# Expert weights of a streamed mixture of experts: whole matrices of 2 MB in place of half matrices of 1 MB

## Chip, cores and metric

One core of one Trainium2 chip runs the whole program: two transformer layers of one kind, then two of another, on 512 tokens of width 1024 in float32. The metric is the device time of one execution in microseconds (us), the median of several runs.

## The reference, cut to what matters

The second pair of layers ends each layer with a hierarchical mixture of experts: 32 experts, two chosen for each of 512 tokens, so 1024 rows to compute. The rows of an expert are taken together in blocks:

```python
def expert_block(args):
    xb, e = args
    return (jax.nn.silu(xb @ w_gate[e]) * (xb @ w_up[e])) @ w_down[e]
```

w_gate[e] and w_up[e] are 1024 x 512, w_down[e] is 512 x 1024, each 2 MB. Each row is then scaled by its gate value and added to its token. The two expert layers are called the first and the second stage here.

## The kernel before

Each stage is one call of expert_phase. A router on VectorE finds which experts have rows, and writes a table of blocks. The rows lie in groups of 64 ("halves", class Half). A stage is a walk over steps (class Span, function walk): a step is one expert with one group of 64 rows, or, every fourth step from step 2 on and five times in all, a "wide" step with two groups that use the same weights. Steps 0 and 1 belong to experts 0 and 16, whatever the router says, so their weights can be loaded before the router is done. Steps 0 to 21 are written out; after them comes a loop of 15 rounds of two steps, in which the rounds that the table doesn't need are skipped, and then two last steps and an end.

Weights come as half matrices (class ExpertWeights): a gate or up half is 512 of the 1024 input rows, laid out as 128 partitions with 4 x 512 numbers (8 KB) each; a down half likewise 256 of the 512 rows. There are 12 places of 1 MB in SBUF: for even and odd steps each four for gate and up and two for down. SP issues every load, in the order of its program. In step n (function step under block.sync) it loads for step n:

- the first half of gate and up when step n - 2 has used its own first halves (semaphore first_used, counted once a step by TensorE),
- the second half of gate and up when the up product of step n - 2 is done (up_done),
- the two down halves of step n - 1 when the down product of step n - 3 is done (down_done),
- and then it stores the 64 x 1024 results of step n - 3 (L2743) when VectorE has written them.

GpSimd gathers the token rows of a later step with an indirect DMA (L2791), on a queue of its own. Before the first step SP issues three halves of expert 0, then a store of the router's last row of tokens, and then all other halves of experts 0 and 16.

TensorE, in step n: up part 0 (gate and up products over the first half of the inputs), turning the hidden rows of step n - 1 (L2853), up part 1 (second half), turning the token rows of step n + 1 (L2820), and the down product of step n - 1 (L2870). Each part waits for its own two half matrices (L2831). ScalarE applies silu, VectorE multiplies and scales; both follow TensorE. The turns read every fourth (rows) or every second (hidden) element, since the layout "(p k)" gives a partition neighbouring input rows:

```python
    def features(self, a, k, tiles):
        part, step = divmod(k, tiles)
        return a[:, part * tiles * P + step:(part + 1) * tiles * P:tiles]
```

Of the kernel before, what the change touches and what calls it, by code (L numbers as in the profile page):

```python
# [6 lines left out]
F32 = mybir.dt.float32  # L7
# [7 lines left out]
P = 128  # L15
# [4 lines left out]
KD = D // P  # L20
# [71 lines left out]
class Phase:  # L92
# [5 lines left out]
    def __init__(self, nc, name):  # L98
        self.nc, self.name = nc, name
        self.stack = ExitStack()  # L100
        self.sems = []
# [56 lines left out]
class Weights:  # L158
# [3 lines left out]
    SLOT = 2048  # L162
# [1484 lines left out]
D_EXP = 512  # L1647
TOP_E = 2
HALF = P // 2
# [558 lines left out]
class NormRoute:  # L2208


    VECTORS = 3 * KD

    def __init__(self, nc, ph, G, router, gain, both, squares, rows, features, vector_bank):

        self.nc, self.G, self.router = nc, G, router
# [410 lines left out]
def walk(eng, further, step):  # L2626


    for n in range(FIXED):
        step(n)  # L2630
    more = further()
    with eng.Fori(0, FURTHER) as j:
        with eng.If(more > j):
            for odd in range(2):
                step(FIXED + odd, j)
    for odd in range(2):
        step(FIXED + odd, more, last=(odd == 1))
    step(FIXED + 2, more, end=True)
    return more


UP_SLOTS, DOWN_SLOTS = 4, 2
PLACES = UP_SLOTS + DOWN_SLOTS
KU = KD // 2
KDN = D_EXP // P // DOWN_SLOTS


class ExpertWeights:

    def __init__(self, nc, ctx, i, G):
        self.i, self.d = i, G["d"]
        self.ranked_by = ctx.enter_context(nc.sbuf_tensor(f"expert{i}_ranked_by", [P, 2 * P + TT * EXPERTS], F32))
        self.raw = ctx.enter_context(nc.sbuf_tensor(f"expert{i}_w_raw", [P, 2 * PLACES, Weights.SLOT], F32))
        self.loaded = [nc.alloc_semaphore(f"expert{i}_w_loaded{r}") for r in range(2 * PLACES)]

    def place(self, parity, r):

        return UP_SLOTS * parity + r if r < UP_SLOTS else 2 * UP_SLOTS + DOWN_SLOTS * parity + r - UP_SLOTS

    def view(self, parity, r):

        return self.raw[:, self.place(parity, r), :].rearrange("p (k n) -> p k n", k=KU if r < UP_SLOTS else KDN)

    def load(self, sp, r, parity, e):

        name, part = (("moe_w_gate_2", 0), ("moe_w_up_2", 0), ("moe_w_gate_2", 1), ("moe_w_up_2", 1), ("moe_w_down_2", 0), ("moe_w_down_2", 1))[r]
        tiles = KU if r < UP_SLOTS else KDN  # L2670
        k0 = part * tiles * P
        sp.dma_start(self.raw[:, self.place(parity, r), :],
                     self.d[name][self.i, bass.ds(e, 1), k0:k0 + tiles * P, :].rearrange("o (p k) n -> p (o k n)", p=P)
                     ).then_inc(self.loaded[self.place(parity, r)], 16)

    def features(self, a, k, tiles):

        part, step = divmod(k, tiles)
        return a[:, part * tiles * P + step:(part + 1) * tiles * P:tiles]


def expert_phase(nc, i, G, weights, router):
# [4 lines left out]
    UP, DOWN = UP_SLOTS, DOWN_SLOTS  # L2687
    with Phase(nc, f"expert{i}") as ph:
        loaded = weights.loaded
        ph.sems += loaded + [router.rows_stored, router.last_row_stored]  # L2690
        xg = [ph.sb(f"x_rows{s}", [HALF, D]) for s in range(2)]
        xT = ph.sb("x_turned", [P, 2, KD, HALF])
# [8 lines left out]
        rows_loaded = [ph.sem(f"rows_loaded{s}") for s in range(2)]  # L2701
        rows_turned = ph.sem("rows_turned")
        x_copied = ph.sem("x_copied")
        first_used = ph.sem("first_used")
        up_done = ph.sem("up_done")
        silu_done = ph.sem("silu_done")
        hidden_done = ph.sem("hidden_done")
# [7 lines left out]
        ps, ident, d = G["ps"], G["ident"], G["d"]  # L2715
# [14 lines left out]
        @block.sync  # L2730
        def _(sp):
            table = G["block_table"]

            def expert_of(s):
                if s.j is None and s.n < FIRST:
                    return FIRST_EXPERTS[s.n]
                at = slice(s.n, s.n + 1) if s.j is None else bass.ds(s.at(), 1)
                return sp.value_load(table[0:1, at], min_val=0, max_val=EXPERTS - 1)

            def store(s, done=None):  # L2740
                for h in s.halves:
                    sp.wait_ge(y_done, h.at(1) * 2)
                    sp.dma_start(G["y_dram"][bass.ds(h.first_row(), HALF), :], y[:, h.parity, :]).then_inc(done or stored[h.parity], 16)  # L2743

            def step(n, j=None, last=False, end=False):
                this, before = Span(n, j), Span(n - 1, j)
                if n == FIRST:
                    sp.wait_ge(chain.table_set, 1)
                to_up = expert_of(this) if n >= 2 and not end else None
                to_down = expert_of(before) if n >= 3 else None  # L2750
                if to_up is not None:
                    sp.wait_ge(first_used, this.at(-1))
                    for r in range(2):
                        weights.load(sp, r, this.parity, to_up)
                    sp.wait_ge(up_done, before.halves[0].at())
                    for r in range(2, UP):
                        weights.load(sp, r, this.parity, to_up)
                if to_down is not None:
                    sp.wait_ge(down_done, Span(n - 2, j).halves[0].at())
                    for r in range(UP, PLACES):  # L2760
                        weights.load(sp, r, before.parity, to_down)
                if n >= 3:
                    store(Span(n - 3, j))

            first, second = FIRST_EXPERTS
            for r in range(3):
                weights.load(sp, r, 0, first)
            sp.wait_ge(last_row_done, 1)
            sp.dma_start(G["h_dram"][SEQ - P:SEQ, :], router.last_row).then_inc(router.last_row_stored, 16)
            weights.load(sp, 3, 0, first)  # L2770
            for r in range(UP):
                weights.load(sp, r, 1, second)
            for r in range(UP, PLACES):
                weights.load(sp, r, 0, first)
            sp.wait_ge(router.rows_stored, 16 * (TT - 1))
            sp.wait_ge(router.last_row_stored, 16)
            for r in range(UP, PLACES):
                weights.load(sp, r, 1, second)
            more = walk(sp, further(sp), step)
            for n in (FIXED, FIXED + 1):  # L2780
                store(Span(n, more), last_stored)
            sp.wait_ge(last_stored, 32)
# [29 lines left out]
        def _(pe):  # L2812
# [5 lines left out]
            def turn_rows(h):  # L2818
                for k in range(KD):
                    last = nc.tensor.transpose(rows_bank(h)[:, k * HALF:(k + 1) * HALF],  # L2820
                                               weights.features(xg[h.parity], k, KU), ident[0:HALF, 0:HALF])
                last.then_inc(rows_turned, 1)

            def hidden_ready(h):
# [2 lines left out]
                    pe.wait_ge(hidden_copied, h.at(-1))  # L2827

            def up_part(s, part, ready, following):
                for w in range(2):  # L2830
                    pe.wait_ge(loaded[weights.place(s.parity, 2 * part + w)], s.loads())  # L2831
                for h in s.halves:
                    if part == 0:
                        pe.wait_ge(x_copied, h.at(1))
                        if h.n >= 2:
                            pe.wait_ge(hidden_done, h.at(-1))
                    for k in range(KU):
                        kk = KU * part + k
                        for w in range(2):
                            if (h, k, w) == (s.halves[-1], KU - 1, 1):  # L2840
                                for f in following:
                                    ready(f)
                            out = up_bank(h)[HALF * (1 - w):HALF * (2 - w), :]
                            last = nc.tensor.matmul(out, xT[:, h.parity, kk, :], weights.view(s.parity, 2 * part + w)[:, k, :],  # L2844
                                                    start=(kk == 0), stop=(kk == KD - 1))
                    if part == 1:
                        last.then_inc(up_done, 1)
                if part == 0:
                    last.then_inc(first_used, 1)

            def turn_hidden(h):
                for k in range(D_EXP // P):
                    last = nc.tensor.transpose(hidden_bank(h)[:, k * HALF:(k + 1) * HALF],  # L2853
                                               weights.features(hid[:, h.parity, :], k, KDN), ident[0:HALF, 0:HALF])
                last.then_inc(hidden_turned, 1)

            def down(s, h, following):
# [3 lines left out]
                for r in range(DOWN):  # L2861
                    if h.n == s.halves[0].n:
                        pe.wait_ge(loaded[weights.place(s.parity, UP + r)], s.loads())
                    for k in range(KDN):
                        kk = KDN * r + k
                        for c in range(2):
# [1378 lines left out]
```

## Time and profile before

| | |
|---|---|
| median of 3 runs | 3070.44 us (3069.48 to 3073.02) |
| the profiled execution | 3072.22 us, of which the span 3070.4 us |
| TensorE matmul busy | 2767.7 us, 90% of the span |
| VectorE busy | 1666.1 us, 54% |
| SP's load queue | 641.99 MB, 56.4% of 16 engines' span |
| first stage, second stage | about 1633 to 2113 us, and 2523 to 3038 us |

A span is the time from the first to the last instruction. In the rows below PE is TensorE, PEld its weight load, DVE VectorE, ACT ScalarE, POOL GpSimd and SP SyncE; SPq is SP's queue of DMA issues. A matmul's time is that of one instruction, several of which are under way together. L2844 is line 2844 of the kernel.

### The profile page before, as it was taken

Reading aid. Unit: us, or ns where it says so; the run is one execution under the profiler, and the core shown is the slowest. Engines: PE = TensorE matmul, PEld = TensorE weight load, DVE = VectorE, ACT = ScalarE, POOL = GpSimd, SP = SyncE. Lnnn points to the kernel's source line nnn. Section 1 sums busy time; section 2 is a strip of 40 time slices with the busy share of each in tenths; the row PEclk is TensorE's granted clock in tenths of the full one; section 3 lists DMA queues with packets and bytes.
Section 4 is the critical chain, followed back from the end, with each engine's and each line's share of the span. In section 5 each row is a group of like instructions: output and inputs, shape, how many; then the busy total and the mean of one; then the engine's idle time right before and its main releaser. Section 6 shows DMA issues by size and latency. Waiting matters only on the chain. (4 is left out here: it accounts for less than half of the span.)

```text
span 3070.4 us, 35701 instructions
## 1 busy us (share of the span) xinstructions
PE 2767.7 (90%) x13310; PEld 1842.5 (60%) x13310; DVE 1666.1 (54%) x2353; ACT 678.3 (22%) x1198; POOL 413.7 (13%) x259
## 2 busy tenths in 40 slices
PE   9998999999988999978996999985998987999984
PEld 7777788877777888844774343332765773333331
DVE  5576798565575998565885221213478753212113
ACT  1243211021233111046231000002335520000001
POOL 0120112311100113300000000001334101000001
PEclk9999999999989999988997999997999998999997
DMA  5132665314233664236317999998312329999997
GB/s 191 56 138 69 215 226 177 110 69 162 92 116 96 220 212 155 104 124 165 82 62 287 396 411 402 413 406 301 105 60 78 117 100 369 405 405 402 406 420 285
DMA packets 243566, 660.96 MB, mean 215 GB/s; under 512 B 24496, under 2 KB 141212, under 8 KB 190668
## 3 DMA queue, kind: packets, MB, share of 16 engines
q1 hardware_dynamic: 235660, 641.99, 56.4%
q0 software_dynamic: 7744, 16.79, 1.7%
q8 instruction: 104, 1.70, 0.2%
q14 instruction: 58, 0.48, 0.0%
HBM read 615.68 MB, written 52.48 MB: 218 GB/s over the span
## 5 line engine op out<-in xcount | busy, mean ns | idle before, releaser
L2844 PE MATMUL bank<-expert_w_raw,expert_x_turned 128*64 128x512 f32 x2176 | 517.2, 623 | 65.2 <-DMA expert_w_raw<-in_moe_w_up_dram 41.1
L2844 PEld LDWEIGHTS bank<-expert_w_raw,expert_x_turned 128*64 128x64 f32 x2176 | 162.1, 142 | 359.7 <-issue 356.1
L153 PE MATMUL bank<-first_XH,first_w_high 128*128 128x512 f32 (+1 forms) x944 | 369.9, 392 | 0.0
L154 PE MATMUL bank<-first_XL,first_w_high 128*128 128x512 f32 (+1 forms) x944 | 363.3, 385 | 0.0
L155 PE MATMUL bank<-first_XH,first_w_low 128*128 128x512 f32 (+1 forms) x944 | 363.2, 385 | 0.0
L2936 DVE TENSOR_TENSOR expert_hidden<-expert_silu,bank 64x512 f32<-64x512 f32 x68 | 46.2, 680 | 451.3 <-ACT expert_silu L2912 451.0
L233 DVE TENSOR_TENSOR first_w_low<-first_w_raw,first_w_high 128x2048 fp32r<-128x2048 f32 (+2 forms) x94 | 287.2, 3055 | 3.2
L2947 DVE TENSOR_TENSOR expert_y<-bank,expert_y_gain 64x512 f32<-64x512 f32 x136 | 93.6, 688 | 298.0 <-DMA y_rows<-expert_y 166.0
L2870 PE MATMUL bank<-expert_w_raw,expert_hidden_turned 128*64 128x512 f32 x1088 | 246.2, 597 | 1.3 <-ACT expert_hidden_turned L2906 1.3
L153 PEld LDWEIGHTS bank<-first_XH,first_w_high 128*128 128x128 f32 x944 | 179.7, 190 | 44.2 <-issue 9.8
L154 PEld LDWEIGHTS bank<-first_XL,first_w_high 128*128 128x128 f32 x944 | 179.6, 190 | 37.0 <-issue 2.9
L155 PEld LDWEIGHTS bank<-first_XH,first_w_low 128*128 128x128 f32 x944 | 179.4, 190 | 35.0
L231 DVE CAST first_w_high<-first_w_raw 128x2048 fp32r<-128x2048 f32 (+2 forms) x94 | 111.6, 1187 | 161.7 <-PE bank L155 136.6
L2791 POOL DMA_INDIRECT expert_x_rows<-h_rows,slot_token x68 | 66.3, 975 | 786.8 <-PE bank L2820 772.6
L2906 ACT COPY expert_hidden_turned<-bank 128x256 f32<-128x256 f32 x68 | 25.3, 372 | 604.8 <-PE bank L2853 603.7
L2870 PEld LDWEIGHTS bank<-expert_w_raw,expert_hidden_turned 128*64 128x64 f32 x1088 | 73.6, 136 | 128.1 <-issue 123.0
L1472 ACT ACTIVATE ffn_conv<-bank,ffn_taps 128x512 f32<-128x512 f32 x88 | 68.4, 780 | 361.8 <-PE bank L155 361.8
L1577 POOL TENSOR_TENSOR ffn_hidden<-ffn_gate,ffn_conv 128x512 f32<-128x512 f32 x44 | 92.3, 2099 | 378.9 <-DVE ffn_conv L1511 378.9
L153 PE MATMUL bank<-first_w_high,ffn_hidden_high 128*128 128x512 f32 x352 | 139.6, 397 | 1.6 <-DVE first_w_low L233 1.6
L153 PE MATMUL bank<-first_w_high,first_XH 128*128 128x512 f32 x320 | 131.1, 410 | 10.5 <-PEq L119 9.7
L154 PE MATMUL bank<-first_w_low,ffn_hidden_high 128*128 128x512 f32 x352 | 139.2, 395 | 0.0
L155 PE MATMUL bank<-first_w_high,ffn_hidden_low 128*128 128x512 f32 x352 | 139.2, 395 | 0.0
(558 smaller groups left out, 4668.3 us busy)
## 6 DMA issues: line engine op xcount, KB each, us to landing
expert_w_raw<-in_moe_w_gate_dram SPq DMA_DIRECT2D x116, 1024.0 KB, 17.7
expert_w_raw<-in_moe_w_up_dram SPq DMA_DIRECT2D x116, 1024.0 KB, 20.3
expert_w_raw<-in_moe_w_down_dram SPq DMA_DIRECT2D x116, 1024.0 KB, 22.2
ffn_mod_w<-in_ada_w_dram SPq DMA_DIRECT2D x48, 1024.0 KB, 4.9
first_w_raw<-in_w_up_dram SPq DMA_DIRECT2D x88, 512.0 KB, 6.4
first_w_raw<-in_w_down_dram SPq DMA_DIRECT2D x22, 1024.0 KB, 4.8
first_w_raw<-in_w_in_dram SPq DMA_DIRECT2D x20, 1024.0 KB, 5.0
y_rows<-expert_y SPq DMA_DIRECT2D x68, 256.0 KB, 16.7
```

Of the source, the lines that this page charges most:

```text
L153: nc.tensor.matmul(out, rounded(st[0]), rounded(mv[0]), start=start, stop=False)
L154: nc.tensor.matmul(out, rounded(st[0]), rounded(mv[1]), start=False, stop=False)
L155: return nc.tensor.matmul(out, rounded(st[1]), rounded(mv[0]), start=False, stop=stop)
L231: self.nc.vector.tensor_copy(rounded(high), raw).then_inc(self.high, 1)
L233: self.nc.vector.tensor_tensor(rounded(low), raw, high, ALU.subtract).then_inc(self.split, 1)
L1472: nc.scalar.activation(conv[:, i % 6, :], ps[i % BANKS][:, :], ACT.Identity, bias=taps[:, 3, ch:ch + 1], scale=taps[:, 2, ch:ch + 1]).then ...
L1577: nc.gpsimd.tensor_tensor(H[:, j, :], gate[:, j % 2, :], conv[:, (2 * j + 1) % 6, :], ALU.mult).then_inc(glu_done, 1)
L2791: pool.indirect_dma_start(xg[h.parity][:, :], None, G["h_dram"][:, :], bass.IndirectOffsetOnAxis(ap=G["slot_token"][0:HALF, h.row:h.row + ...
L2844: last = nc.tensor.matmul(out, xT[:, h.parity, kk, :], weights.view(s.parity, 2 * part + w)[:, k, :], start=(kk == 0), stop=(kk == KD - 1))
L2870: last = nc.tensor.matmul(down_bank(h)[HALF * c:HALF * (c + 1), :], hT[:, h.parity, kk, :], weights.view(s.parity, UP + r)[:, k, c * BANK: ...
L2936: nc.vector.tensor_tensor(hid[:, h.parity, :], sg[:, h.parity, :], up_bank(h)[0:HALF, :], ALU.mult).then_inc(hidden_done, 1)
L2947: nc.vector.tensor_tensor(y[:, h.parity, c * BANK:(c + 1) * BANK], down_bank(h)[at, :], gain[at, :], ALU.mult).then_inc(y_done, 1)
```

## The change

Each matrix is loaded by one transfer of 2 MB, 16 KB a partition. There are six places of 2 MB in the same room. The semaphore first_used is gone: SP loads gate and up of step n together when the up product of step n - 2 is done. TensorE waits for both whole matrices ahead of up part 0, and for the whole down matrix ahead of the down product. The order of TensorE's instructions and their number stay as they are. The turns read every eighth (rows) or every fourth (hidden) element. Before the first step SP issues one whole matrix (2 MB) instead of three halves ahead of the store of the router's last row.

```diff
-UP_SLOTS, DOWN_SLOTS = 4, 2
+UP_SLOTS, DOWN_SLOTS = 2, 1
-KU = KD // 2
-KDN = D_EXP // P // DOWN_SLOTS
+KDN = D_EXP // P
 class ExpertWeights:
+    SLOT = 2 * Weights.SLOT
...
     def load(self, sp, r, parity, e):
-        name, part = (("moe_w_gate_2", 0), ("moe_w_up_2", 0), ("moe_w_gate_2", 1), ("moe_w_up_2", 1), ("moe_w_down_2", 0), ("moe_w_down_2", 1))[r]
-        tiles = KU if r < UP_SLOTS else KDN
-        k0 = part * tiles * P
+        name = ("moe_w_gate_2", "moe_w_up_2", "moe_w_down_2")[r]
         sp.dma_start(self.raw[:, self.place(parity, r), :],
-                     self.d[name][self.i, bass.ds(e, 1), k0:k0 + tiles * P, :].rearrange("o (p k) n -> p (o k n)", p=P)
+                     self.d[name][self.i, bass.ds(e, 1), :, :].rearrange("o (p k) n -> p (o k n)", p=P)
                      ).then_inc(self.loaded[self.place(parity, r)], 16)
     def features(self, a, k, tiles):
-        part, step = divmod(k, tiles)
-        return a[:, part * tiles * P + step:(part + 1) * tiles * P:tiles]
+        return a[:, k:tiles * P:tiles]
...
                 if to_up is not None:
-                    sp.wait_ge(first_used, this.at(-1))
-                    for r in range(2):
-                        weights.load(sp, r, this.parity, to_up)
                     sp.wait_ge(up_done, before.halves[0].at())
-                    for r in range(2, UP):
+                    for r in range(UP):
                         weights.load(sp, r, this.parity, to_up)
...
             first, second = FIRST_EXPERTS
-            for r in range(3):
-                weights.load(sp, r, 0, first)
+            weights.load(sp, 0, 0, first)
             sp.wait_ge(last_row_done, 1)
             sp.dma_start(G["h_dram"][SEQ - P:SEQ, :], router.last_row).then_inc(router.last_row_stored, 16)
-            weights.load(sp, 3, 0, first)
+            weights.load(sp, 1, 0, first)
...
             def up_part(s, part, ready, following):
-                for w in range(2):
-                    pe.wait_ge(loaded[weights.place(s.parity, 2 * part + w)], s.loads())
+                if part == 0:
+                    for w in range(UP):
+                        pe.wait_ge(loaded[weights.place(s.parity, w)], s.loads())
...
-                if part == 0:
-                    last.then_inc(first_used, 1)
```

## Rows read from the trace of the kernel before

**Rows 1.** DMA issues of the page: count, KB each, median us to landing.

```profile
expert_w_raw<-in_moe_w_gate_dram SPq DMA_DIRECT2D x116, 1024.0 KB, 17.7
```

**Rows 2.** TensorE's waits in total: us, times, longest.

```profile
PE bank L2844 <- DMA expert_w_raw<-in_moe_w_up_dram: 41.1, 23, 4.9
```

**Rows 3.** Windows in the first stage: length, busy by engine, granted clock, DMA share, GB/s.

```profile
1645.00:1657.00 12.00, 1.96 (x16) 1.78 (x16) 10.21 (x25) 2.08 (x3) 4.44 (x4) 0.50 1.01 426
1668.00:1672.00 4.00, 4.00 (x22) 1.45 (x20) 0.00 (x0) 0.00 (x0) 0.00 (x0) 0.99 0.36 65
1700.00:2000.00 300.00, 292.23 (x1414) 116.56 (x1412) 62.15 (x93) 23.19 (x48) 21.67 (x23) 0.99 1.01 407
```

**Rows 4.** Timeline of SP's queue near both stages' starts: start us, us, issue.

```profile
1670.19 0.35 SPq L2672 DMA_DIRECT2D expert_w_raw<-in_moe_w_gate_dram  x1
...
1673.59 0.33 SPq L2672 DMA_DIRECT2D expert_w_raw<-in_moe_w_gate_dram  x1
...
1704.10 0.33 SPq L2672 DMA_DIRECT2D expert_w_raw<-in_moe_w_gate_dram  x1
...
2595.69 0.33 SPq L2672 DMA_DIRECT2D expert_w_raw<-in_moe_w_gate_dram  x1
```

**Rows 5.** Tile expert_w_raw, the one load issued at 1670.19.

```profile
DMA to landing us min/median/max: 4.9/4.9/4.9
```

**Rows 6.** Tile y_rows, the first result store of each stage.

```profile
L2743 SPq DMA_DIRECT2D y_rows<-expert_y x1: 562/562/562, 1689.6 to 1689.6; - x1
...
DMA to landing us min/median/max: 12.8/12.8/12.8
...
L2743 SPq DMA_DIRECT2D y_rows<-expert_y x1: 503/503/503, 2581.2 to 2581.2; - x1
...
DMA to landing us min/median/max: 12.3/12.3/12.3
```

**Rows 7.** Windows early in the program: tokens and first weights, then constants alone.

```profile
6.00:10.00 4.00, 1.68 (x9) 1.28 (x8) 3.12 (x4) 1.17 (x2) 0.00 (x0) 1.00 1.04 417
36.00:42.00 6.00, 6.00 (x28) 4.99 (x27) 5.24 (x6) 0.59 (x1) 0.00 (x0) 1.00 0.99 422
```

**Rows 8.** Tile expert_x_rows: gathers of the first stage, then the first one alone.

```profile
L2791 POOL DMA_INDIRECT expert_x_rows<-h_rows,slot_token x33: 942/942/2046, 1653.5 to 2055.1; - x33
...
DMA to landing us min/median/max: 6.2/7.0/9.7
...
DMA to landing us min/median/max: 9.0/9.0/9.0
```

**Rows 9.** Timeline of TensorE, end of the first stage; idle time before in brackets.

```profile
2059.15 3.65 PE L2844 MATMUL bank<-expert_w_raw,expert_x_turned 128*64 128x512 f32 x16 [1.24 <-DMA expert_w_raw<-in_moe_w_up_dram]
...
2066.05 3.65 PE L2844 MATMUL bank<-expert_w_raw,expert_x_turned 128*64 128x512 f32 x16 [2.63 <-DMA expert_w_raw<-in_moe_w_up_dram]
...
2081.24 5.27 PE L2844 MATMUL bank<-expert_w_raw,expert_x_turned 128*64 128x512 f32 x16 [6.84 <-issue]
```

**Rows 10.** TensorE's last waiting step of the second stage, and its last load's landing.

```profile
2985.06 5.35 PE L2844 MATMUL bank<-expert_w_raw,expert_x_turned 128*64 128x512 f32 x16 [2.47 <-DMA expert_w_raw<-in_moe_w_up_dram]
...
L2672 SPq DMA_DIRECT2D expert_w_raw<-in_moe_w_up_dram x1: 1017/1017/1017, 2964.1 to 2964.1; - x1
...
DMA to landing us min/median/max: 25.6/25.6/25.6
```

**Rows 11.** Lines by form, first stage: the turns of token rows and hidden rows.

```profile
L2820 PE MATMUL bank<-ident,expert_x_rows 64*128 64x64 f32 x264 | 38.6, 287 | 10.7 <-DMA expert_x_rows<-h_rows,slot_token 10.7
...
L2853 PE MATMUL bank<-ident,expert_hidden 64*128 64x64 f32 x132 | 21.7, 290 | 0.0
```

**Rows 12.** Timeline of TensorE in the wide step 2: hidden turns, up part 1.

```profile
1696.21 0.69 PE L2853 MATMUL bank<-ident,expert_hidden 64*128 64x64 f32 x4
1696.83 7.09 PE L2844 MATMUL bank<-expert_w_raw,expert_x_turned 128*64 128x512 f32 x32
```

More of the change, by code:

```diff
@@ L2655, in __init__ @@
         self.ranked_by = ctx.enter_context(nc.sbuf_tensor(f"expert{i}_ranked_by", [P, 2 * P + TT * EXPERTS], F32))
-        self.raw = ctx.enter_context(nc.sbuf_tensor(f"expert{i}_w_raw", [P, 2 * PLACES, Weights.SLOT], F32))
+        self.raw = ctx.enter_context(nc.sbuf_tensor(f"expert{i}_w_raw", [P, 2 * PLACES, self.SLOT], F32))
         self.loaded = [nc.alloc_semaphore(f"expert{i}_w_loaded{r}") for r in range(2 * PLACES)]
     def place(self, parity, r):
-        return UP_SLOTS * parity + r if r < UP_SLOTS else 2 * UP_SLOTS + DOWN_SLOTS * parity + r - UP_SLOTS
+        return UP_SLOTS * parity + r if r < UP_SLOTS else 2 * UP_SLOTS + parity
     def view(self, parity, r):
-        return self.raw[:, self.place(parity, r), :].rearrange("p (k n) -> p k n", k=KU if r < UP_SLOTS else KDN)
+        return self.raw[:, self.place(parity, r), :].rearrange("p (k n) -> p k n", k=KD if r < UP_SLOTS else KDN)
     def load(self, sp, r, parity, e):
-        name, part = (("moe_w_gate_2", 0), ("moe_w_up_2", 0), ("moe_w_gate_2", 1), ("moe_w_up_2", 1), ("moe_w_down_2", 0), ("moe_w_down_2", 1))[r]
-        tiles = KU if r < UP_SLOTS else KDN
-        k0 = part * tiles * P
+        name = ("moe_w_gate_2", "moe_w_up_2", "moe_w_down_2")[r]
         sp.dma_start(self.raw[:, self.place(parity, r), :],
-                     self.d[name][self.i, bass.ds(e, 1), k0:k0 + tiles * P, :].rearrange("o (p k) n -> p (o k n)", p=P)
+                     self.d[name][self.i, bass.ds(e, 1), :, :].rearrange("o (p k) n -> p (o k n)", p=P)
                      ).then_inc(self.loaded[self.place(parity, r)], 16)
     def features(self, a, k, tiles):
-        part, step = divmod(k, tiles)
-        return a[:, part * tiles * P + step:(part + 1) * tiles * P:tiles]
+        return a[:, k:tiles * P:tiles]
 def expert_phase(nc, i, G, weights, router):
@@ L2703, in expert_phase @@
         x_copied = ph.sem("x_copied")
-        first_used = ph.sem("first_used")
         up_done = ph.sem("up_done")
@@ L2820, in turn_rows @@
                     last = nc.tensor.transpose(rows_bank(h)[:, k * HALF:(k + 1) * HALF],
-                                               weights.features(xg[h.parity], k, KU), ident[0:HALF, 0:HALF])
+                                               weights.features(xg[h.parity], k, KD), ident[0:HALF, 0:HALF])
                 last.then_inc(rows_turned, 1)
@@ L2836, in up_part @@
                             pe.wait_ge(hidden_done, h.at(-1))
[L2837 to L2840, printed above, removed]
+                    for k in range(KD // 2 * part, KD // 2 * (part + 1)):
+                        for w in range(UP):
+                            if (h, k % (KD // 2), w) == (s.halves[-1], KD // 2 - 1, 1):
                                 for f in following:
@@ L2843, in up_part @@
                             out = up_bank(h)[HALF * (1 - w):HALF * (2 - w), :]
-                            last = nc.tensor.matmul(out, xT[:, h.parity, kk, :], weights.view(s.parity, 2 * part + w)[:, k, :],
-                                                    start=(kk == 0), stop=(kk == KD - 1))
+                            last = nc.tensor.matmul(out, xT[:, h.parity, k, :], weights.view(s.parity, w)[:, k, :],
+                                                    start=(k == 0), stop=(k == KD - 1))
                     if part == 1:
                         last.then_inc(up_done, 1)
-                if part == 0:
-                    last.then_inc(first_used, 1)
             def turn_hidden(h):
```

## The prediction

> **What bounds the kernel now.** I read the DMA issues first, then the windows over the two expert stages, then the timelines of TensorE and of SP's queue, and last what TensorE waits for. Each half matrix is one issue of 1024 KB; the row for the gate matrices stands for three alike (gate, up, down), 348 transfers in all [rows 1]. Counting gate halves, 58 experts are streamed; 33 row gathers less 5 wide steps give 28 steps in the first stage [rows 8], so the second has 30.
>
> The windows carry the argument. From 1700 to 2000 us the DMA engines are at a share of 1.01 and move 407 GB/s, while TensorE is busy for 292 of 300 us [rows 3]. Both look full, but only one sets the end: an expert is 6.29 MB, so 14.8 us at the 426 GB/s that weights alone reach [rows 3], more with the gathers and stores between, and a step with one half takes TensorE less: two parts of 3.65 us [rows 9] with 0.6 for turning the hidden rows between [rows 12], then row turns and the down product. TensorE first lives on two experts loaded ahead and then waits for weights, 41.1 us in 23 waits over both stages [rows 2]. The end of a stage thus follows from three things: how long the load stream was empty near its start, the stream's rate, and what TensorE still has to do after a late landing. The change touches all three.
>
> **The start of the stream.** In the first stage the stream runs empty around 1668 to 1672 us (share 0.36, 65 GB/s) [rows 3]. It restarts with the first half of step 2's gate, issued at 1670.19, as soon as the first half of step 0 is used; the second half goes out at 1673.59, when all of step 0's up product is done [rows 4]. After the change everything of step 2 waits for that second moment, 3.4 us later. A transfer into an empty stream lands 4.9 us after its issue [rows 5], of which 1.05 MB at 426 GB/s is 2.5, so 2.4 us are start and receipt.
>
> The next place is step 4: its matrices go into the places of step 2, which is wide (two groups of 64 rows). Its second pair is issued at 1704.10 (2595.69 in the second stage) [rows 4]; after the change all four go then, first bytes counted 2.4 us later, at 1706.5 and 2598.1. The older work in the stream ends with the first y store, issued at 1689.6 and landed 12.8 us later, at 1702.4, and 2581.2 plus 12.3 = 2593.5 in the second stage [rows 6]. Moved by the 3.4 us it would end at 1705.8 and 2596.9, before the new pair can start. The stream is thus late by 1706.5 - 1702.4 = 4.1 and 2598.1 - 2593.5 = 4.6 us, the 3.4 us included: **+8.7 us** for both stages. Between 0 (if TensorE, not the stream, decided later) and 10: a little above, should step 3 wait too. I take the worked-out value, since TensorE later waits for this very stream.
>
> The first transfers lie differently too: one gate of 2 MB instead of three halves ahead of the router's last row. The stream can pause there for up to 2.4 us; that is covered by the empty stretch at 1668. The row's own store goes out behind 1 MB less; whoever waits for it (GpSimd, VectorE, ScalarE) goes on with the router, whose list sends the first gather only at 1653.5 [rows 8].
>
> **The rate.** A piece for one partition becomes 16 KB instead of 8 KB. Per unit of share the weights move 426 / 1.01 = 422 GB/s [rows 3]. The nearest rows: constants with 31 KB a partition, alone in the stream, 422 / 0.99 = 426; tokens and weights with pieces of 4 KB and less 417 / 1.04 = 401 [rows 7]. One engine's time a piece is 16 times its bytes over that: 1172 ns for 31,236 B, 311 for 8192, at most 163 for 4096. A straight line through the upper two leaves 4.5 ns a piece, through the lower two 16; twice as long pieces save half of that on each 311, 0.7% to 2.6%. I take 1.2%, nearer the upper rows, which are one kind of transfer alone. Up to the step whose landing decides (26 experts of 28, 28 of 30) the stream carries 54 experts, 54 x 14.8 = 799 us of weights: **-9.6 us**, between -5.6 and -20.8.
>
> The Trainium skill (DMA: Bandwidth & Descriptors, Anatomy of one DMA — SWDGE (gpsimd) path) gives a fixed cost of about 2.0 us a transfer beside bytes over 436 GB/s; 174 transfers fewer would then be worth 348 us. The trace disagrees where the queue is deep: 1.05 MB in each 2.46 us is what 426 GB/s [rows 3] means, with no room for 2 us a transfer; the cost shows only in an empty stream [rows 5].
>
> **The first gather.** The first rows come from a GpSimd gather while the stream is full: 9.0 us to landing, where the shortest under way takes 6.2 [rows 8]. It has 64 rows, four to each of 16 engines. If an engine takes turns, four pieces of 16 KB stand ahead instead of four of 8 KB: 4 x 0.31 = 1.2 us. TensorE's first product waits for it, and all later issues with it: **+1.2 us a stage, +2.4**, between 0 and 4.8. Later gathers have about a whole step to land. That page (Queues, rings and completion order) says that an engine goes round the queues packet by packet; no row here shows the packets.
>
> **The end of a stage.** TensorE now begins an up product when both matrices have landed, not half of each. While the stream is the bound this only moves a wait, but the last time it waits, work is left over. First stage: one part starts at 2059.15, the second at 2066.05, on the landing; after that step TensorE idles 6.84 us on nothing the profile shows (the skipped rounds of the loop) and runs without a wait to the end [rows 9]. After the change the first part starts at 2066.05: the second and all after it come 3.65 + 0.6 = 4.2 us later. The idle time ahead of it grows too (the two waits of that step become one); a part begun after a longer idle took 5.27 instead of 3.65 [rows 9], so 1.6 more. Second stage: the last waiting step starts at 2985.06 on its first half; its second half, issued at 2964.1, lands 25.6 us later, at 2989.7 [rows 10]. Its first part is slow already (5.35), so only the 4.6 us count. Together **+10.4 us**, between 0 (weights ahead at that point) and 12.
>
> **What costs nothing.** SP issues 174 transfers fewer, but it is the stream, not SP, that is full. The turns of rows and of hidden read every 8th and 4th element instead of every 4th and 2nd; these two steps now take 287 and 290 ns [rows 11], so the step makes no difference; if it did by 3%, 12 turns of 0.15 us a half would be 0.05 us, hidden wherever the stream is the bound. In wide steps the places come free late: two parts of 7.09 us [rows 12] with 0.6 between is 14.8 us after a landing, while one down, one gate and up, and one down are still queued: 8.4 MB, 19.7 us. With 2.4 to restart, 2.5 us are left as cover.
>
> **The sum.** 8.7 - 9.6 + 2.4 + 10.4 = +11.9 us on a profiled execution of 3072.2 us (span 3070.4, 1.8 around it). That execution is 1.8 above the median of 3070.4; on the median it gives **3082 us**.
>
> **The rivals.** (a) *The bigger pieces pay* (ends faster). From 1700 to 2000 the stream moves 407 where weights alone reach 426 [rows 3], 4.5% lost to gathers and stores. If longer pieces halve that (2.2% of 799 us, -18) and the rate gain is 2.6% (-20.8), the sum is 8.7 + 2.4 + 10.4 - 38.8 = -17: 3053 us. It decides once the stream gains over 27.6 us, 3.5%. For it: the loss is there. Against it: the same bytes go through the same engines. 0.17. (b) *It cancels*: rate gain at its upper end, -20.8, gives +0.7: 3071 us. The 31 KB rows speak against it. 0.19. (c) *Wide steps drain the stream*: the cover of 2.5 us is thin; a slow part (1.6) and a gather in the wrong place use it up, and each of the ten wide steps adds 1 to 2 us: some +15, 3097 us. 0.10. (d) *The pieces go out in 8 KB as before*, the change doing less than it says: no rate gain, 3092 us. 0.08. (e) *Each transfer has its own cost in the stream*: the 2.4 us of a lone one [rows 5] times 174 would be -418, 2664 us; the rate of 426 GB/s speaks against it: under 0.01, within (a)'s share; this is the page's rule on the fixed cost. (f) My forecast, 3076 to 3091: 0.46.
>
> A median can be told from no change here at about 0.2%, 6 us. Slower: (c), (d), (f) = 0.64; same 0.19; faster 0.17. The range leaves out most of (a) below and the far end of (c) above, two tenths in all: 3065 to 3100.
>
> **What would show it.** Gate, up and down issued 58 times each at 2048 KB. A first-stage stream that is empty until about 1676, against 1672; step 4's weights landing some 4 us later. Stream-bound windows at 428 GB/s or more without gathers, against 423 to 426. The last waiting step's two parts back to back. Wrong would be: TensorE's waits shorter in sum and the stage's end earlier (a); dips of the share below 0.9 after each wide step (c); an unchanged number of packets (d).

## The result and the profile after

The changed kernel takes 3095.69 us (median of 6 runs, 3084.82 to 3098.32), the kernel before beside it 3071.05 us (6 runs, 3066.69 to 3074.22): a ratio of 1.0076, 95% interval 1.0062 to 1.0091. It is slower by 24.6 us where 11.9 were forecast: the sign and the range held, the size was twice the forecast. The time lies above the forecast's own band of 3076 to 3091 us, and inside the range only because that was drawn wider, to take in rival (d) and most of (c). Timed again later (e7 below) the loss was 19.3 us, inside that band. The profiled execution took 3095.38 us (span 3093.5), 23.2 more than that of before.

The page of the changed kernel: packets by size, then queue, packets, MB and share of 16 engines' span, then TensorE's up product (busy, mean ns; idle time ahead of it), then an issue row.

```profile
DMA packets 218507, 660.93 MB, mean 214 GB/s; under 512 B 21712, under 2 KB 138428, under 8 KB 187884
...
q1 hardware_dynamic: 210604, 641.98, 55.7%
...
L2835 PE MATMUL bank<-expert_w_raw,expert_x_turned 128*64 128x512 f32 x2176 | 528.6, 634 | 76.3 <-issue 44.1
...
expert_w_raw<-in_moe_w_gate_dram SPq DMA_DIRECT2D x58, 2048.0 KB, 15.1
```

The same rows of the kernel before, as far as they were not shown:

```profile
q1 hardware_dynamic: 235660, 641.99, 56.4%
...
L2844 PE MATMUL bank<-expert_w_raw,expert_x_turned 128*64 128x512 f32 x2176 | 517.2, 623 | 65.2 <-DMA expert_w_raw<-in_moe_w_up_dram 41.1
```

The change does what it says: half the issues at twice the size [rows 1], and 25,056 packets fewer on SP's queue. The queue's engines were busy for 55.7% of 3093.5 = 1723.1 us against 56.4% of 3070.4 = 1731.7: 8.6 us less, near the 9.6 forecast. That nearness proves little: in e7, the same kernel, they were busy for 56.1% of 3086.4 = 1731.5 us, as long as before. TensorE stood idle ahead of the up products for 11.1 us more (76.3 against 65.2), and the products themselves took 11.4 us more (528.6 against 517.2). Whatever the queue gained did not reach TensorE.

Windows of the changed kernel, columns as in [rows 3]: the start of the first stage, weights alone at two places, the place after the wide step 2 in the first and in the second stage, the long stretch, and the first and last of eleven windows of 50 us (1725 to 1975 and 2640 to 2940).

```profile
1672.00:1676.00 4.00, 4.00 (x18) 1.43 (x16) 0.00 (x0) 0.00 (x0) 0.00 (x0) 0.80 0.20 44
1676.00:1680.00 4.00, 2.83 (x18) 1.41 (x16) 1.28 (x2) 0.59 (x1) 0.51 (x1) 1.00 0.42 74
...
1647.00:1656.00 9.00, 1.96 (x16) 1.78 (x16) 7.25 (x21) 0.86 (x1) 0.21 (x1) 0.50 1.00 426
2549.00:2557.00 8.00, 1.96 (x16) 1.78 (x16) 6.25 (x20) 0.65 (x1) 0.00 (x0) 0.50 1.01 430
...
1708.00:1710.00 2.00, 2.00 (x13) 0.63 (x8) 0.00 (x0) 0.22 (x1) 0.00 (x0) 1.00 0.46 178
2610.00:2612.00 2.00, 2.00 (x16) 1.12 (x14) 0.38 (x1) 0.59 (x1) 0.00 (x0) 1.00 0.01 2
...
1700.00:2000.00 300.00, 286.15 (x1368) 111.83 (x1364) 60.84 (x91) 22.24 (x46) 20.69 (x22) 0.97 1.00 403
...
1725.00:1775.00 50.00, 46.55 (x220) 17.66 (x218) 9.44 (x14) 2.90 (x6) 3.02 (x4) 0.97 1.01 417
2890.00:2940.00 50.00, 44.69 (x206) 16.57 (x204) 9.34 (x14) 2.90 (x6) 2.82 (x3) 0.93 1.01 409
```

The stream is nearly empty from 1672 to 1680; before, it was so from 1668 to 1672 [rows 3], and this profile's stage starts 2.1 us later (its first gate issue at 1635.2 against 1633.1). It runs empty a second time after the wide step 2 (178 GB/s, and 2 GB/s in the second stage). TensorE is busy for 286 of the 300 us to 2000 where it had 292.

TensorE in the changed kernel, by its timeline (start, length; idle time ahead of it in brackets): the first rows and first products of the first stage, one place in its middle, and its end.

```profile
1665.67 1.14 PE L2811 MATMUL bank<-ident,expert_x_rows 64*128 64x64 f32 x8 [11.24 <-DMA expert_x_rows<-h_rows,slot_token]
1667.69 10.01 PE L2835 MATMUL bank<-expert_w_raw,expert_x_turned 128*64 128x512 f32 x32 [0.88 <-DVE expert_x_turned L2917]
...
1679.88 5.35 PE L2835 MATMUL bank<-expert_w_raw,expert_x_turned 128*64 128x512 f32 x16 [1.17 <-DVE expert_x_turned L2917]
...
1759.47 8.49 PE L2835 MATMUL bank<-expert_w_raw,expert_x_turned 128*64 128x512 f32 x32 [3.45 <-issue]
...
2073.44 5.09 PE L2835 MATMUL bank<-expert_w_raw,expert_x_turned 128*64 128x512 f32 x16 [4.64 <-DMA expert_w_raw<-in_moe_w_up_dram]
2079.08 3.65 PE L2835 MATMUL bank<-expert_w_raw,expert_x_turned 128*64 128x512 f32 x16
...
2094.01 5.05 PE L2835 MATMUL bank<-expert_w_raw,expert_x_turned 128*64 128x512 f32 x16 [6.67 <-issue]
```

The end is as forecast: the last waiting step's two parts follow each other (2073.44, 2079.08), where before the first part was done by the time the second landed [rows 9]. The row at 1759.47 names nothing as its releaser ("issue"); its up matrix went out at 1738.77 and took 20.6 us:

```profile
1738.77 0.38 SPq L2669 DMA_DIRECT2D expert_w_raw<-in_moe_w_up_dram  x1
```
```profile
DMA to landing us min/median/max: 20.6/20.6/20.6
```

So it landed at 1759.4, 0.1 us before the product began. The wait was one for the stream, and TensorE is behind the stream as early as that. The same holds for most of the changed kernel's "issue" row in the totals of the waits (us, times, longest): ten of its twelve waits, 31.5 of the 44.1 us, end within 0.1 us of the landing of an up matrix, and the other two (6.67 and 5.93 us) are the skipped rounds of the loop at the two ends.

```profile
PE bank L2835 <- issue: 44.1, 12, 6.7
PE bank L2835 <- DMA expert_w_raw<-in_moe_w_up_dram: 28.2, 9, 5.6
```

### The profile page after: what moved, and what is told of

The parts are those of the page before. It is cut to its first block and busy times, and to the rows that moved or that the text cites. A ratio compares the mean times of both kernels' runs of the same rounds, so it can differ in the third digit from the quotient of the medians.

```text
span 3093.5 us, 35199 instructions
## 1 busy us (share of the span) xinstructions
PE 2772.8 (90%) x13310; PEld 1837.6 (59%) x13310; DVE 1666.0 (54%) x2353; ACT 677.8 (22%) x1198; POOL 414.5 (13%) x259
## 3 DMA queue, kind: packets, MB, share of 16 engines
q1 hardware_dynamic: 210604, 641.98, 55.7%
## 5 line engine op out<-in xcount | busy, mean ns | idle before, releaser
L2835 PE MATMUL bank<-expert_w_raw,expert_x_turned 128*64 128x512 f32 x2176 | 528.6, 634 | 76.3 <-issue 44.1
L154 PEld LDWEIGHTS bank<-first_XL,first_w_high 128*128 128x128 f32 x944 | 179.9, 191 | 37.1 <-issue 2.9
## 6 DMA issues: line engine op xcount, KB each, us to landing
expert_w_raw<-in_moe_w_up_dram SPq DMA_DIRECT2D x58, 2048.0 KB, 19.6
```

Of the source, the lines that this page charges most:

```text
L154: nc.tensor.matmul(out, rounded(st[0]), rounded(mv[1]), start=False, stop=False)
L2835: last = nc.tensor.matmul(out, xT[:, h.parity, k, :], weights.view(s.parity, w)[:, k, :], start=(k == 0), stop=(k == KD - 1))
```

## The experiments

Each kernel was timed in five rounds against the kernel before on the same chip; every ratio and every difference of medians below is against those. The ratio is worked out from all runs and need not equal the quotient of the medians: e1's is 9.5 us where its medians differ by 11.7. "Late" is worked out from the trace: when both the gate and the up matrix of a step have landed, counted from the stage's first gate issue, less the same in the kernel before. I take step 4, which follows the second empty stretch, and the last waiting step (25 in the first stage, 27 in the second), and add both stages. One profile of each kernel stands behind it.

### The two halves of the change, and transfer against piece

**e1** (kernel before; TensorE waits for whole matrices, the loads stay as they were):

```diff
-                for w in range(2):
-                    pe.wait_ge(loaded[weights.place(s.parity, 2 * part + w)], s.loads())
+                if part == 0:
+                    for w in range(UP):
+                        pe.wait_ge(loaded[weights.place(s.parity, w)], s.loads())
```

> The kernel before with one part of the change: TensorE waits for all four halves of gate and up ahead of up part 0; transfers of 1 MB and their issue as before. Theory (late start of the load stream plus late end of each stage): the end alone, some 5 us a stage, so about +10 us, 3081 us, the stream itself not late at step 4. Rival (the later wait is absorbed, all of the loss comes from late issue): no change, 3071 us.

Measured: 3083.41 us against 3071.76, +11.7; ratio 1.0031 (1.0016 to 1.0045). Late at the last waiting step by -0.7 us: the stream is that of before, so all of the loss is the end. Its timeline there, TensorE:

```profile
2068.15 6.33 PE L2845 MATMUL bank<-expert_w_raw,expert_x_turned 128*64 128x512 f32 x16 [5.90 <-DMA expert_w_raw<-in_moe_w_up_dram]
2075.03 3.65 PE L2845 MATMUL bank<-expert_w_raw,expert_x_turned 128*64 128x512 f32 x16
```

The same landing now releases two parts instead of one, and the first is slow after a gap of 5.90 us: 2075.03 - 2068.15 = 6.9 us from the landing to the second part, where the kernel before began it on the landing [rows 9].

**e2** (kernel before; all four halves are issued when the up product of step n - 2 is done):

```diff
-                    sp.wait_ge(first_used, this.at(-1))
-                    for r in range(2):
-                        weights.load(sp, r, this.parity, to_up)
                     sp.wait_ge(up_done, before.halves[0].at())
-                    for r in range(2, UP):
+                    for r in range(UP):
```

> The kernel before with the other part: all four halves of gate and up of a step are issued when the up product two steps earlier is done; TensorE waits by halves as before, transfers of 1 MB. Theory: step 4's weights land 4 to 6 us later in each stage and the stage ends later by that, +8 to +12 us, 3079 to 3083 us. Rival (the stream was late because of the longer first gather and slow first products, not because of the issue): within 3 us of before, 3074 us at most.

Measured: 3078.48 us, +6.7, a little less than expected; ratio 1.0018 (1.0008 to 1.0028). Late by 7.0 us at step 4 and by 7.7 at the last waiting step: what the start loses is not made up.

**e3**, and **e10** as its repeat (e1 and e2 together, transfers of 1 MB as before):

> Both parts together with transfers of 1 MB: the change without its bigger transfers. Theory: the parts add, +18 to +24 us, 3089 to 3095 us, and the stream stays as late at the end of a stage as at step 4, where the changed kernel makes up 3 us on the way. Rival (bigger pieces pay much more than that): above 3105 us. Rival (bigger pieces cost, by the slower gathers): below 3086 us.

> Both waits of the change with transfers of 1 MB, once more, beside the same with 2 MB transfers on one chip. Theory (transfers as such don't matter): stages together 18 us longer than before, as with 2 MB; 3086 to 3090 us. Rival (a transfer of 2 MB costs more than two of 1 MB): again 6 us or more under the kernel with 2 MB transfers.

Measured: e3 3083.51 us, +11.8, ratio 1.0043 (1.0029 to 1.0056); e10 3087.36 against 3067.99, +19.4, ratio 1.0060 (1.0047 to 1.0073). The two parts alone add to 18.4 (15.0 by the ratios, against 13.2 and 18.4 for e3 and e10). So they add up as far as two timings of one kernel agree, and the order of release and wait alone, with not one byte more in a piece, makes most of the loss. e3 came out below 3086 us, where its expectation would have it if long pieces cost time; its repeat did not.

**e4**, and **e12** as its repeat (kernel after, but each transfer of 2 MB in two pieces of 8 KB a partition):

```diff
-        sp.dma_start(self.raw[:, self.place(parity, r), :],
-                     self.d[name][self.i, bass.ds(e, 1), :, :].rearrange("o (p k) n -> p (o k n)", p=P)
+        sp.dma_start(self.raw[:, self.place(parity, r), :].rearrange("p (q m) -> p q m", q=2),
+                     self.d[name][self.i, bass.ds(e, 1), :, :].rearrange("o (q p k) n -> p (o q) (k n)", p=P, q=2)
...
```

> The changed kernel with each 2 MB transfer cut into two pieces of 8 KB a partition, so 174 transfers, but as many pieces as before. Theory (the time is per piece): as both parts with 1 MB, some 3 to 7 us over the changed kernel's stage times, first gathers as fast as before (7.2 us median against 8.5). Rival (the time is per transfer): like the changed kernel, 3094 us, stages of 489 and 522 us.

> The changed kernel with pieces of 8 KB in 2 MB transfers, once more, beside both waits with 1 MB transfers. Theory: as 1 MB transfers, 3086 to 3090 us, stages together 18 to 20 us longer than before. Rival (cost of the 2 MB transfer): 6 us above the 1 MB run.

Measured: e4 3091.13 us, +19.4, ratio 1.0063 (1.0049 to 1.0076); e12 3088.45, +20.5, ratio 1.0071 (1.0057 to 1.0084). On each of the two chips the transfers of 2 MB came out behind, by 7.6 us (e4 and e3) and by 1.1 us (e12 and e10), with overlapping intervals in both pairs; and the pairs differ in one thing more, since e3 and e10 keep the start of before (three halves ahead of the router's last row) and e4 and e12 have that of the change. So a difference of a few us between 1 MB and 2 MB stays open, and none in favour of the fewer transfers is seen. The Trainium skill (DMA: Bandwidth & Descriptors, Anatomy of one DMA — SWDGE (gpsimd) path) gives a fixed cost of about 2.0 us for each DMA issued from GpSimd; paid one after the other on SP's queue, 174 transfers fewer would have gained 348 us by an estimate from that figure. In this deep queue the runs show nothing of it.

**e7** (the changed kernel again, beside e5, e6 and e8 on their chip):

> The changed kernel once more, on the same chip as the others. Theory: 3090 to 3095 us, stages some 10 us longer each than before (488 and 521 us); a second look at how late the first product starts and how slowly it runs.

Measured: 3088.74 us against 3069.47, +19.3; ratio 1.0064 (1.0050 to 1.0078). With 16 KB pieces the loss is thus 24.6 and 19.3 (mean 22.0), with 8 KB pieces in the same order of work 19.4 and 20.5 (mean 19.9). Longer pieces gained nothing that these runs can tell.

### The long piece

**e5** (kernel before; only the down matrix in one transfer of 2 MB with 16 KB a partition):

```diff
-UP_SLOTS, DOWN_SLOTS = 4, 2
+UP_SLOTS, DOWN_SLOTS = 4, 1
...
```

> The kernel before with the down matrix alone in one transfer of 2 MB and 16 KB a partition; gate and up in halves, issued and waited for as before. Theory (bigger pieces save about 1% of a transfer's time, and cost only what waits on them): a third of the weights gains 1%, -2 to -3 us, 3069 us, within the noise. Rival (a transfer of 2 MB by itself costs time, through the gathers that stand behind longer pieces): slower by 3 us or more, 3075 us.

Measured: 3071.72 us, +2.3; ratio 1.0009 (0.9998 to 1.0019): a third of the weights in pieces twice as long, with no gain, and neither the gain of 2 to 3 us nor the loss of 3 that were weighed. Its first gathers took 10.1 and 9.4 us, against 9.0 [rows 8] and 7.6 (second stage) before. With the order of issue as it was, step 4 is late by 5.1 us and the last waiting step by 6.3; but this profile is of its slowest run, 3080.32 us.

**e6** (kernel after; gate and up of expert 0 both ahead of the store of the router's last row):

```diff
-            weights.load(sp, 0, 0, first)
+            for r in range(UP):
+                weights.load(sp, r, 0, first)
             sp.wait_ge(last_row_done, 1)
...
-            weights.load(sp, 1, 0, first)
```

> The changed kernel with gate and up of expert 0 (4 MB) issued ahead of the store of the router's last row, so that the stream can't pause there. Theory (the pause of some 2 us moves the first loads into the first gather's time and with it the first product): the first weights land 2 us earlier and the first product starts 1 us earlier, -2 to -4 us on the changed kernel of the same chip. Rival (the empty stretch before step 2's loads swallows the pause): no change.

Measured: 3089.88 us, +20.4; ratio 1.0073 (1.0060 to 1.0086). The first product did not start earlier: 34.1 us after the first stage's first issue, 32.5 in the changed kernel. The pause of the stream behind a single matrix is not where the loss is.

**e11** (kernel after; the two down matrices of experts 0 and 16 are issued only when the first rows have been gathered):

```diff
-            for r in range(UP, PLACES):
-                weights.load(sp, r, 0, first)
...
+            sp.wait_ge(rows_loaded[0], 16)
+            for r in range(UP, PLACES):
+                weights.load(sp, r, 0, first)
```

> The changed kernel with the first two down matrices issued only when the first gather has landed, so that it shares the stream with gate and up alone. Theory (the gather stands behind long pieces, and the first product and the next loads' issue with it): first gather 2 to 3 us shorter, first product 2 us earlier, stream restarted earlier, -3 to -6 us on the changed kernel. Rival (the gather costs nothing in the end): no change, or slower as the stream is empty while it waits.

Measured: 3084.54 us against 3067.99, +16.6, 5.4 us under the changed kernel's mean of 22.0, which was timed apart from it; ratio 1.0049 (1.0035 to 1.0063). Its first gather alone:

```profile
DMA to landing us min/median/max: 6.6/6.6/6.6
```

In the changed kernel, the first gather of each stage, and all of the program:

```profile
DMA to landing us min/median/max: 9.5/9.5/9.5
...
DMA to landing us min/median/max: 9.1/9.1/9.1
...
DMA to landing us min/median/max: 6.7/8.5/11.2
```

In e12, all of the program with the same transfers in 8 KB pieces:

```profile
DMA to landing us min/median/max: 6.2/7.5/9.8
```

With the two down matrices held back the first gather lands 3 us sooner, step 4 is late by 6.8 us instead of 15.8 (13.6 in e7), and the last waiting step by 1.6 instead of 9.7 (9.0). The gathers' median of 8.5 us belongs to the piece and not to the transfer: 7.5 in e12, 7.3 in e4. The Trainium skill (DMA: Bandwidth & Descriptors, Queues, rings and completion order) says that an engine serves the queues in turn, packet by packet; a gather that takes longer the longer the other queue's pieces are agrees with it.

The two sizes of piece, four profiles each (late, us, both stages). The order of issue within the steps is the same; ahead of the router's last row lies one matrix (after, e7, e9, e4, e12), two (e6) or three halves (e3, e10):

| pieces | kernels | at step 4 | at the last waiting step | made up on the way |
|---|---|---|---|---|
| 16 KB | after, e6, e7, e9 | 15.8, 15.8, 13.6, 17.5; mean 15.7 | 9.7, 9.5, 9.0, 13.4; mean 10.4 | 5.3 |
| 8 KB | e3, e10, e4, e12 | 9.8, 7.6, 11.9, 8.1; mean 9.4 | 8.8, 6.2, 9.7, 6.0; mean 7.7 | 1.7 |

The long pieces do gain, 3.6 us more on the way, but they start 6.3 us behind, and in the mean they end 2.7 us behind the short ones. After, e7 and e9 against e4 and e12, which issue in exactly the same order, give 2.8, 5.6 and 2.8. At step 4 and on the way the two groups are apart; at the end they overlap (9.0 and 9.7), so that last difference isn't settled.

### The end of a stage

**e8** (kernel before) and **e9** (kernel after): the loop runs only the rounds that the table needs, instead of 15 rounds of which the others are skipped.

```diff
-    with eng.Fori(0, FURTHER) as j:
-        with eng.If(more > j):
+    with eng.If(more > 0):
+        with eng.Fori(0, more) as j:
```

> The kernel before with the loop over further steps running only as many rounds as the table needs, in place of 15 rounds of which 12 or 13 are skipped. Theory (the skipped rounds hold TensorE for some 6 us at each stage's end while the weights have landed): TensorE's idle time there falls from 6.8 and 5.9 us to what the landing leaves, about 2 us less a stage and some for the slow part after the idle time, -4 to -10 us, 3062 to 3067 us. Rival (the stream alone sets the end): no change.

> The changed kernel with the loop that runs only the rounds the table needs. Theory (the changed kernel's end is the last waiting step's whole up product, then the skipped rounds, then work without waits): without the skipped rounds the end follows the last step's landing plus a whole up product, 3 to 4 us earlier a stage than the changed kernel, -6 to -8 us, about 3083 us where before is 3070 us; it stays some 15 us above the kernel before with the same loop (3065 us). Rival (the late end comes from the skipped rounds alone): the gap to the kernel before with the same loop falls to the late start, 8 us.

Measured: e8 3065.23 us against 3069.47, -4.2, ratio 0.9984 (0.9975 to 0.9993); e9 3083.24 against 3067.99, +15.3, ratio 1.0052 (1.0034 to 1.0070). The end of e8's first stage, TensorE:

```profile
2069.58 3.65 PE L2844 MATMUL bank<-expert_w_raw,expert_x_turned 128*64 128x512 f32 x16 [2.70 <-DMA expert_w_raw<-in_moe_w_up_dram]
...
2080.31 5.35 PE L2844 MATMUL bank<-expert_w_raw,expert_x_turned 128*64 128x512 f32 x16 [2.39 <-DMA expert_w_raw<-in_moe_w_up_dram]
```

And of e9's:

```profile
2083.82 3.65 PE L2835 MATMUL bank<-expert_w_raw,expert_x_turned 128*64 128x512 f32 x16 [0.69 <-DMA expert_w_raw<-in_moe_w_up_dram]
...
2099.09 3.65 PE L2835 MATMUL bank<-expert_w_raw,expert_x_turned 128*64 128x512 f32 x16 [2.81 <-DMA expert_w_raw<-in_moe_w_up_dram]
```

The idle 6.84 us on nothing [rows 9] are gone; the steps after the loop now wait for their weights, and the end of the stage follows the last landing. e8 is faster than both kernels. The loss between the short-loop kernels stays: 15.3 + 4.2 = 19.5 us, each against the kernel before on its own chip. So it is not that a late stream happened to meet the skipped rounds. As a gain over the changed kernel (e7) e9's is 4.0 us (19.3 - 15.3), about that of e8 over the kernel before and less than expected.

## Why the forecast had the sign right and half the size

**The end of a stage: right, mechanism and size.** Forecast +10.4. In the changed kernel the last waiting step's up product ends 10.9 and 9.6 us later than before (counted from the stage's first gate issue), of which its landing is late by 5.1 and 4.6: the end itself costs 5.8 + 5.0 = 10.8. e1, which has nothing else, loses 11.7 in its median.

**The start of the stream: right for the order of issues.** Forecast +8.7. With 8 KB pieces and the new order step 4 is late by 9.4 (mean of four), e2's by 7.0. Both empty stretches came where they were put: the loads of step 2 go out 42.7 us after the stage's first issue where the first half went at 37.1, 5.6 later (3.4 and 1.2 for the gather were forecast), and the second stretch lies right after the wide step 2. Together with the end the order of work was forecast at 19.1; e3, e10, e4 and e12 measured 11.8 to 20.5.

**The first gather: mis-sized.** Forecast +2.4, at most 4.8. Step 4 of the kernels with long pieces is late by 6.3 more than that of those with short ones (5.6 where the order of issue is exactly the same). The wait itself came as forecast: the first product starts 0.9 and 1.9 us later after the stage's first issue (32.5 against 31.5 and 32.0 against 30.1), 2.8 in sum. What the step left out lies behind it. The first products of a stage are quick or slow: step 0 took 10.01 us with the granted clock at 0.50 from 1668 to 1672, the level of 1.2 GHz; the kernel before had 8.79 at 0.99 there, after a gap of 10.71 us instead of 11.24. The row at 1679.88 shows the same in step 1, 5.35 instead of 3.65:

```profile
1662.54 1.22 PE L2820 MATMUL bank<-ident,expert_x_rows 64*128 64x64 f32 x8 [10.71 <-DMA expert_x_rows<-h_rows,slot_token]
1664.64 8.79 PE L2844 MATMUL bank<-expert_w_raw,expert_x_turned 128*64 128x512 f32 x32 [0.87 <-DVE expert_x_turned L2928]
...
1675.62 3.65 PE L2844 MATMUL bank<-expert_w_raw,expert_x_turned 128*64 128x512 f32 x16 [1.09 <-DVE expert_x_turned L2928]
```

These are of the kernel before, and of the changed one the window with its granted clock:

```profile
1668.00:1672.00 4.00, 4.00 (x11) 1.07 (x9) 0.65 (x4) 0.00 (x0) 0.58 (x1) 0.50 0.97 345
```

Steps 0 and 1 of both stages took 37.5 us on average in the four kernels with long pieces and 34.7 in those with short ones: 2.8 of the 6.3. Whether the longer gap causes it isn't settled: the slow form of step 1 came in 7 of 10 stages of the kernels whose gate, up and down have long pieces and in 7 of 18 of the others, and the kernel before has it too, in its second stage; so part of the 2.8 may be chance. The first product's start, from the stage's first issue, makes 2.1 of the 6.3 (32.7 and 32.6 us in the means of after, e7 and e9, 31.5 and 31.7 in those of e3, e10, e4 and e12; e6, whose first loads lie otherwise, is left out), which is the gather's term as forecast. The other 1.4 us were not traced.

**The rate: this step failed.** It credited the stage with 1.2% on every byte, -9.6 us. For weights alone about 1% is there: 426 at a share of 1.00 and 430 at 1.01 are 426 GB/s a unit of share, against 422 before [rows 3]. But the stage's stream is not weights alone. Over the eleven windows of 50 us the kernel before moved 406.7 GB/s on average and the changed one 408.1, 0.3% (406.6 in e7; 405.7 and 405.4 in e4 and e12 with their short pieces); from 1700 to 2000, with the second empty stretch in it, 403 against 407. In the landings the long pieces made up 5.3 us and the short ones 1.7, so 3.6 of the 7.8 us that 1.2% is for the 44 experts between step 4 and the last waiting steps. Some of the rest are short gaps in the stream behind wide steps, shown under rival (c). The gathers that take 8.5 us instead of 7.2 (medians of the programs) may take more of it; no run held the gathers back for a whole stage, so that is argued and not shown. With the gather's term the long piece was forecast to win 7.2 us; it brought nothing that the landings (2.7 us behind, the groups overlapping) or the medians (about 2 behind) can tell. These two steps, the rate and the start behind long pieces, are the miss.

**The rivals.** (a) and (b) needed more rate than the windows show. (d) is refuted by the packets, (e) by e3, e10, e4 and e12. (c) is there, but small. All eleven windows of 50 us have a share of 0.99 or more, but windows of 2 us at the end of a wide step's up product show gaps. From the second stage of the changed kernel, a wide step's first part in TensorE's timeline, and two such windows:

```profile
2862.39 9.98 PE L2835 MATMUL bank<-expert_w_raw,expert_x_turned 128*64 128x512 f32 x32 [5.74 <-issue]
...
2743.00:2745.00 2.00, 2.00 (x16) 1.12 (x14) 0.42 (x1) 0.59 (x1) 0.00 (x0) 1.00 0.70 289
2879.00:2881.00 2.00, 2.00 (x16) 1.12 (x12) 0.31 (x1) 0.59 (x1) 0.00 (x0) 1.00 0.62 258
```

The prediction put the wide steps at nothing, with a cover of 2.5 us. This part began on a landing after an idle time and took 9.98 us where 7.09 were counted, 2.9 more: the cover was gone when the next loads could be issued. The two windows and a third (1977 to 1979, share 0.79) cost 0.60 + 0.76 + 0.42 = 1.8 us of the stream in this profile, where (c) had 15. The kernel before has no window of 2 us with a share under 0.9 between the loads of step 4 and the last waiting step.

The sum by the profiles: start 15.8 (forecast 11.1), made up -6.1 (-9.6), end 10.8 (10.4), together 20.5 where 11.9 were forecast; the two stages, from the first gate issue to the last down product, took 1010.2 us instead of 990.7, +19.5. The other 3.6 us of the profiled 23 lie outside the stages, in code that the change doesn't touch, and are no cost of the change that these runs show: in e7 the stages took 19.6 us longer and the whole span 16.0, in e3 18.4 and 11.4.

## What to carry to other kernels

When a stream of weights sets the time, a bigger unit of loading and waiting has a price that is not in its rate: places come free later, the stream runs empty twice near its start, and the last product waits for twice as much; here these were some 20 us a program against about 1% on the bytes. Look at the first empty stretch and at the last step that waits before counting a gain per byte, and take the gain per byte from a stretch with the same mix of gathers and stores, not from weights alone. A loop that runs only the rounds it needs was worth 4 us (ratio 0.9984), since its skipped rounds stood between a landing and its use.

## What was unexpected of the hardware

A gather on GpSimd's queue took 8.4 to 8.5 us (median) beside pieces of 16 KB on SP's queue and 7.1 to 7.5 beside pieces of 8 KB, whether the transfer was of 1 or of 2 MB; the first one fell to 6.6 us when the two down matrices ahead of it were held back. The same first up products of a stage took 8.4 to 10.05 us for step 0, and for step 1 either 7.86 or 9.56, from one profile to another of like kernels.
